# The place of the softmax exponentials among ScalarE's work, in the third group of a dilated attention

### What does this kernel compute?

```python
def dilated_block(q, kv, pos0, bias, window, dil):
    T = q.shape[1]
    nk = window // dil + 1
    t = jnp.arange(T)
    j = jnp.arange(nk)
    rows = window + t[:, None] - j[None, :] * dil
    valid = (pos0 + t[:, None] - j[None, :] * dil) >= 0
    kvg = kv[:, rows].astype(jnp.float32)
    logits = jnp.einsum('bthd,btjhd->bhtj', q.astype(jnp.float32), kvg[:, :, :, 0]) * A_SCALE
    logits = logits + bias.T[None, :, None, :]
    logits = jnp.where(valid[None, None], logits, -jnp.inf)
    lse = jax.nn.logsumexp(logits, axis=-1)
    p = jnp.exp(logits - lse[..., None])
    o = jnp.einsum('bhtj,btjhd->bthd', p, kvg[:, :, :, 1])
    return o, lse
```

### What does the change do?

In group 2 the exponentials of block u+1 move ahead of the copy of block u's transposed weights, as in groups 0 and 1. The bias is still loaded only for g < 2, in the last block.

```diff
             weigh(0)
             ahead()
             for u in range(NB):
-                if g < 2 and u + 1 < NB:
+                if u + 1 < NB:
                     weigh(u + 1)
                 elif g < 2:
                     self.bias_load(act, g + 1)
                 ahead()
                 turned(u)
-                if g == 2 and u + 1 < NB:
-                    weigh(u + 1)
                 ahead()
                 taken(u)
```

### What does the profiler show before the change?

One profiled execution on the slowest core, in us unless ns is written; L12 is line 12 of the kernel. 1 busy time (PEld: TensorE's weight loads), 2 busy tenths in 40 slices (PEclk: granted clock), 3 DMA queues, 4 the chain that ended last, 5 costly groups with the idle time before them and its releaser, 6 DMA issues.

```text
span 3521.7 us, 72784 instructions
## 1 busy us (share of the span) xinstructions
PE 3365.6 (96%) x29284; PEld 3214.7 (91%) x29284; DVE 1810.4 (51%) x2979; ACT 817.9 (23%) x1738; POOL 1032.0 (29%) x462
## 2 busy tenths in 40 slices
PE   8999889999999899999999989999978999999998
PEld 7998878888887799999999989999978999999998
DVE  5113875566467465444444555544565644444446
ACT  3344133233233231111111141111111211111112
POOL 3321211011013043333333332222242433333332
PEclk9999899999999999999999999999989999999999
DMA  5112620010011011111111111111111111111111
GB/s 163 61 62 91 212 88 17 17 34 29 9 49 72 31 54 49 48 48 42 48 45 44 48 49 43 50 50 56 56 63 42 52 47 48 42 48 42 48 48 68
DMA packets 80630, 194.68 MB, mean 55 GB/s; under 512 B 9160, under 2 KB 42612, under 8 KB 80280
## 3 DMA queue, kind: packets, MB, share of 16 engines
q1 hardware_dynamic: 37360, 121.39, 10.9%
q10 hardware_dynamic: 43048, 70.01, 5.9%
HBM read 163.86 MB, written 29.86 MB: 55 GB/s over the span
## 4 chain that ended last, share of the span: by engine, by line
PE 80%; DVE 5%; issue 1%; ACT 1%; DMA 1%; ACTq 0%; POOL 0%; DVEq 0%; POOLq 0%
PE psum L695 21%; PE psum L247 20%; PE psum L717 20%; PE psum L3094 3%; PE psum L2097 2%; PE psum L2114 1%; PE psum L1888 1%; PE psum L2071 1%; DMA s_cache<-cache_a 1%; PE psum L2151 1%; PE psum L2084 1%; PE psum L2013 1%; PE psum L2117 1%; DVE b_YX L2797 0%; PE psum L2177 0%
## 5 line engine op out<-in xcount | busy, mean ns | idle before, releaser
L232 POOL TENSOR_TENSOR w_hi<-w_raw,derived 128x1024 fp32r<-128x1024 f32 x215 | 429.9, 2000 | 2302.8 <-PE psum L247 1349.5
L247 PE MATMUL psum<-act_hi,w_hi 128*128 128x352 f32 x2088 | 702.7, 337 | 30.5 <-DVE act_lo L342 11.3
L247 PE MATMUL psum<-act_hi,w_lo 128*128 128x352 f32 x2088 | 678.4, 325 | 0.0
L247 PE MATMUL psum<-act_lo,w_hi 128*128 128x352 f32 x2088 | 677.3, 324 | 0.0
L234 POOL TENSOR_TENSOR w_lo<-w_raw,w_hi 128x1024 fp32r<-128x1024 f32 x215 | 535.2, 2489 | 16.9
L802 DVE TENSOR_TENSOR x<-x,psum 128x352 f32<-128x352 f32 x768 | 384.7, 518 | 235.1 <-PE psum L717 230.0
L717 PE MATMUL psum<-ff_u_hi,w_hi 128*128 128x352 f32 x1536 | 496.8, 323 | 0.0
L695 PE MATMUL psum<-act_hi,w_hi 128*128 128x352 f32 x1536 | 496.0, 323 | 0.4 <-DVE act_lo L542 0.4
L717 PE MATMUL psum<-ff_u_lo,w_hi 128*128 128x352 f32 x1536 | 494.9, 322 | 0.0
L717 PE MATMUL psum<-ff_u_hi,w_lo 128*128 128x352 f32 x1536 | 494.5, 322 | 0.0
L695 PE MATMUL psum<-act_lo,w_hi 128*128 128x352 f32 x1536 | 492.3, 321 | 0.0
(11 more groups left out here) (462 smaller groups left out, 4568.1 us busy)
## 6 DMA issues: line engine op xcount, KB each, us to landing
w_raw<-weights SPq DMA_DIRECT2D x215, 512.0 KB, 3.5
s_cache<-cache_a ACTq DMA_DIRECT2D x32, 512.0 KB, 6.5
kv<-a_qkv ACTq DMA_DIRECT2D x12, 528.0 KB, 2.7
x<-x_in ACTq DMA_DIRECT2D x8, 528.0 KB, 5.0
y<-end_y SPq DMA_DIRECT2D x12, 352.0 KB, 2.4
c_S_s<-state_c ACTq DMA_DIRECT2D x8, 512.0 KB, 3.4
s_c<-c_S_s ACTq DMA_DIRECT2D x8, 512.0 KB, 2.7
out_raw<-mix ACTq DMA_DIRECT2D x7, 528.0 KB, 7.4
```

What stands on the lines that cost most here:

```text
L232: pool.tensor_tensor(hi, raw, self.zeros, ALU.add).then_inc(s.sem, s.step())
L247: last = pe.matmul(out, w[:, k, :], h[:, k, cols], start=(start and k == ks[0] and m == 0), stop=(stop and k == ks[-1] and m == 2))
```

### How long did it take before?

| | us |
|---|---|
| time, median of 3 runs | 3527.66 (3523.66 to 3530.64) |
| the profiled execution, its own time | 3523.66 |
| its span | 3521.7 |
| TensorE busy | 3365.6 (96%) |
| VectorE busy | 1810.4 (51%) |
| ScalarE busy | 817.9 (23%) |
| GpSimd busy | 1032.0 (29%) |

### Did it help?

Slower: a run takes 0.54% more time than it did.

The changed kernel takes 3548.15 us, the median of five runs (3542.87 to 3552.73), against 3527.66 us before: a ratio of 1.0054, 95% interval 1.004 to 1.0069. It is slower, as forecast, but by 20.5 us and not by 12; the time lies above the stated range. The profiled execution has a span of 3542.7 us, against 3521.7.

The account below looks back on a forecast made before the run. It took a round trip between engines, not an engine's busy time, to set the pace in the third attention group. Loop 11.5 us, less about 2.5, plus 3 for the clock: 12 us, so 3539.5 us, range 3531 to 3546.

Parts of the forecast that it names:

- The loop: Third attention group: moved exponentials close a loop within one block, 5.6 us against 3.33, so 2.3 us more per paying block.
- Which blocks pay: Third group: blocks 0, 2, 4, 5, 6 pay 11.5 us, 1 and 3 hide it; less about 2.5 us, 9 us.
- The clock: End of the third attention group: TensorE's granted clock, already 0.50 there, falls a few blocks earlier, estimated at 3 us.
- The delay at the end: After the third group: sample scores, merge and next cache loads follow in order, so nearly all 12 us reach the end.
- The strongest case against: Early transposes, merging hidden in the longer loop and later cache-transfer waits absorb the cost: about 3527 us; same 0.17, faster 0.04.

### Why the direction was right and the size wrong

The main cause of the measured 20.5 us is a closed round trip between the engines in the eight blocks of the third attention group: each block's value matmuls wait for a copy on ScalarE that now stands behind exponentials which, through VectorE and the scores, wait for the value matmuls of the block before. It made the stage longer by 18.4 us (57.11 instead of 38.70). About half of that, 9.4 us, is the round trip itself; the other half, 9.0 us, is TensorE's clock, which fell to half in the waits. The split comes from a run with idle transposes put into TensorE's waits: its stage took 48.10 us, at a mean granted clock of 0.92, near the 0.94 of the kernel before, where the changed kernel had 0.70.

- **The loop.** The prediction said that putting the exponentials of block u+1 ahead of the copy of block u closes a loop: values of u-1, scores of u+1, VectorE's maximum, exponentials, copy, values of u; and that one turn takes 5.6 us where a block took 3.33. This was right. With the idle transposes, a turn took 5.49 us at a granted clock of 0.99. With the scores issued ahead of the values, so that the loop was open, a block took 3.75 us at full clock and the stage 44.1 us.
- **Which blocks pay.** The prediction said that blocks 1 and 3 hide the loop behind a projection, and that the rest pays about 9 us in all once VectorE's merging work and the last block are taken into account. Right for the loop: with the idle transposes the stage grew by 9.4 us. With the order changed in blocks 1 and 3 alone the kernel took 3531.05 us against 3529.99, a ratio of 1.0 (0.9989 to 1.0011), and from block 2's values to block 3's it was 6.32 us against 6.30.
- **The clock: the step that failed.** The prediction allowed 3 us for a clock that would fall "a few blocks earlier". It was 9.0 us. The clock fell at the first block: TensorE had worked at a granted clock of 1.00 up to there, then waited 3.15 us for the copy, and ran the values of block 0 in 1.97 us instead of 1.10. It came back to 1.00 within the projection of block 1, fell after the next wait of 3.15 us, came back in that of block 3, and from block 4's values on stayed at 0.50 to the end of the stage. The lines of block 0's values after the change, and of block 7's before it:

```profile
320.63 1.97 PE L1136 MATMUL psum<-a_vt,a_pT 128*128 128x64 f32 x8 [3.15 <-ACT a_pT L1215]
```

```profile
349.18 1.97 PE L1136 MATMUL psum<-a_vt,a_pT 128*128 128x64 f32 x8 [0.69 <-ACT a_pT L1215]
```

The 3 us were not worked out from durations. They could have been: the second line is from the trace that the prediction was made from, and values and scores, which lie on the loop, take 1.97 + 1.23 us at half clock instead of 1.10 + 0.71, so 1.4 us a turn; blocks 5 and 6 lost just that. Above all, blocks 1 and 3 were taken for covered. There TensorE works without a wait and sets the pace itself, so at half clock all its work counts: these two blocks lost 2.9 and 2.6 us, more than half of the clock's share, 3.5 us of it in values, scores and transposes and 2.1 in the projections. The Trainium skill, in "TensorE: Matmul & The Clock Gate", section "Loop structure matters more than you think", says that the loop nest determines whether matmuls stay at full rate. The trace agrees in kind, though the nest is the same in both kernels and only the order on ScalarE differs: the same 233 matmuls ran at 0.94 in one order and at 0.70 in the other.

- **The delay at the end.** The prediction said that sample scores, merge and cache loads follow in order and pass nearly all of it on. Right: in the profiled executions the stage ended 17.05 us later, the store of the merged attention was issued 17.25 us later, and the span ended 21 us later; the medians differ by 20.5 us.
- **The strongest case against** was that transposes which no longer wait for exponentials, and merging work hidden in the longer loop, would pay for it. Both were there, but small: TensorE's waits of transposes for exponentials, 2.5 us in all, went away, while the waits of the values for the copy rose from 4.1 to 15.5 us.

With 9 us in place of 3 for the clock the sum would have been 18 us, 3546 us, 2 us below the measured median.

What stays open is the exact share in the timed runs: the split into 9.4 and 9.0 us is that of one profiled execution of each kernel. By the medians the changed kernel lies 20.5 us above the kernel before (interval 14.1 to 24.3) and the one with the idle transposes 7.6 us above it (3.9 to 11.6). So the filler gave back 12.9 us there; the two intervals leave room for the 9.0 us of the stage.

### What carries over to other kernels?

When two steps of a software pipeline trade places on one engine, follow the release of each wait round all engines back to where it began: if the round now closes within one iteration, its whole length is the period, however idle every engine is. Then price the idle time that it leaves on TensorE as clock: take the durations at half rate from the trace, for the work on the loop and, in full, for any block in which TensorE's own work was to hide it. An order that costs nothing in stages with filler work can be the wrong one in a stage without.

### What did the runs show of the hardware?

TensorE's clock did not fall at the same place in every execution. In the kernel with the order changed only in blocks 1 and 3, TensorE did the same work up to block 0's values, with no wait above 0.69 us (0.66 and 0.69, where the kernel before had 0.17 and 0.69), and yet it was at 0.51 from 320 to 323 us, where the kernel before was at 1.00. The time of such a stage in one execution is therefore uncertain by some 3 us here, and the runs of the kernel before spread over 13.7 us.

Further on, two engines raced. VectorE and GpSimd start work on SBUF within 0.05 us of one another. The timelines of both engines before:

```profile
484.24 1.28 DVE L2748 SCALAR_TENSOR_TENSOR b_x<-b_x,vec,b_raw 128x1024 f32<-128x1024 f32 x1
...
484.29 2.98 POOL L232 TENSOR_TENSOR w_hi<-w_raw,derived 128x1024 fp32r<-128x1024 f32 x1 [36.52 <-PE psum L247]
```

and after:

```profile
501.01 3.01 DVE L2746 SCALAR_TENSOR_TENSOR b_x<-b_x,vec,b_raw 128x1024 f32<-128x1024 f32 x1
...
501.04 1.89 POOL L232 TENSOR_TENSOR w_hi<-w_raw,derived 128x1024 fp32r<-128x1024 f32 x1 [35.96 <-PE psum L247]
```

Before, GpSimd's instruction was stretched to 2.98 us; after, VectorE's, from 1.28 to 3.01 us. The work that followed came 16.77 us late at this point and 18.97 us late on TensorE 9 us further on, where it waited longer for a copy on ScalarE (before, then after):

```profile
PE psum L247 <- ACT b_raw L1836: 0.8, 1, 0.8
```

```profile
PE psum L247 <- ACT b_raw L1834: 3.1, 1, 3.1
```

Behind this longer wait TensorE's clock fell once more, which made the delay 20.5 us. The windows view, before and after:

```profile
492.00:496.00 4.00, 4.00 (x27) 4.00 (x26) 3.97 (x5) 3.30 (x7) 0.00 (x0) 1.00 0.31 112
```

```profile
508.80:512.80 4.00, 2.39 (x11) 2.39 (x12) 2.83 (x3) 3.94 (x8) 0.00 (x0) 0.83 0.14 31
512.80:516.80 4.00, 4.00 (x21) 4.00 (x20) 3.97 (x4) 1.53 (x4) 0.00 (x0) 0.75 0.11 42
```

So 2.2 us are the two engines' and 1.6 us the clock's. The clock does not fall each time: with the idle transposes in the attention the same stretching (3.01 and 1.89 us) and the same wait of 3.06 us cost 2.2 us, and the clock stayed at 1.00. Which engine is stretched does not follow the change: the profiled execution with the order changed only in blocks 1 and 3 shows the second picture (3.00 and 1.90 us), the one with the scores issued ahead of the values the first (1.29 and 2.99 us). The Trainium skill, in "SBUF — State Buffer", section "SBUF: two separate sides", says that VectorE and GpSimd share a port pair as an exclusive lock, among others when a VectorE instruction has two SBUF inputs and the GpSimd one reads SBUF, and that whoever starts first has it for the whole instruction. The trace agrees that one of the two is stretched by about the other's time (VectorE by 1.73 us, GpSimd by 1.09). By the recorded starts VectorE came first in all five executions, by 0.05 us in the two where GpSimd was stretched and by 0.02 or 0.03 us in the three where VectorE was, so at this distance the recorded order alone does not tell who wins.
